# A two-layer diffusion trunk on eight cores: the first modulation and the input projection by chunks, its modulation weights in three groups, softmax sums partly on VectorE, exponentials over two tiles

## The chip, the cores and the metric

The kernel runs on the 8 cores of one Trainium2 chip. Each core works on one of the 8 batch elements and shares nothing with the others. The metric is device time of the slowest core, in microseconds (us). The profile is one execution, read on its slowest core, core 7.

## The reference

Two layers work on a latent stream of 2048 tokens and a context of 256 tokens, 2048 channels wide. In each layer:

- `mod = silu(c) @ w_mod + b_mod` gives six vectors of 2048 numbers: shift, scale and gate of the token mixing, then shift, scale and gate of the MLP. The context has its own set.
- `h = rms_norm(x) * (1 + scale) + shift`, then one projection to 2560 columns: 8 query heads, 2 key heads, 2 value heads (128 wide each) and 8 Fourier groups of 128. Queries and keys are RMS-normalised per head and rotated by position (the context's are not rotated).
- Attention: a latent query reads all 2304 keys, a context query the 256 context keys. Softmax is exponential over sum, with no maximum subtracted in this kernel. Beside it a 2-D Fourier transform of the Fourier groups and a 128x128 map each.
- Both groups are normalised, joined and projected (`w_out`); normalised again, gated and added to `x`.
- A gated MLP of width 5632 with a width-3 convolution, again normalised, gated and added.

The last layer needs only keys and values of the context.

## The kernel before, in words

Activations lie with channels on the partitions and tokens on the free axis, in five chunks (`CH`): four of 512 latent tokens and one of 256 context tokens. `hy[c]` holds the modulated input of chunk c as 16 tiles of 128 channels; a projection of 128 columns of one chunk (a "unit") is 16 matrix products into one PSUM bank. All work is recorded in program order by `Sched` and emitted once per engine: every engine, and every DMA queue (`sp` on SyncE, `pq` on GpSimd, `aq` on ScalarE), runs its list strictly in order, and an instruction with a wait holds up all that is behind it on its engine or queue. A queue has 12 transfers in flight at most. `Pipe.defer(n, fn)` puts work off by n units, and `Pipe.tick()` at the end of a unit runs what is due.

The order of a layer is: phase A (modulation of layer 0, projection), F (Fourier), T (attention), O (output projection), U (MLP up and convolution), D (MLP down, and in layer 0 the modulated input of the next layer, written to `HT` and loaded back by `load_h`).

Weights come from DRAM as float32 and are cast to bf16 by the `pq` transfers. `ModBG` computes `mod`: 96 items per layer, each a transfer of one `wmod` block (1 MB of float32) into one of a few slots and 16 matrix products of two columns each into bank 7. `step` computes the oldest item and issues the next load; since the load reuses a slot, the `pq` queue then stands until TensorE has passed that point. `evac_A` turns the first 32 items into shift and scale of the token mixing, `evac_B` the other 64 into the rest.

Phase A of layer 0 begins with `prologue` (32 items, then `evac_A`) and `modulate0`: nine blocks of 256 tokens, each loaded into one of two `xb` buffers, squared on ScalarE, summed over channels by 16 products with a matrix of ones, turned into 1/rms by two ScalarE instructions (`rstd`: Ln, Exp), multiplied on VectorE and modulated by 16 ScalarE instructions. After that come the units, column block by column block (`cbs`) over all chunks, with four weight slots `wqkf`; a block's weights are asked for when its first unit is recorded. After each unit of layer 0 one modulation item is done, and the remaining 64 are spread so. The value projection (18 tiles) stands at the end of the phase. With the last column block, while its queries are still under way, the phase also asks for `WOB`: the 16 blocks of `w_out` cast to bf16, DRAM to DRAM.

A query or key unit has three stages: the square (ScalarE), one unit later the sum by a product with ones, `rstd`, and the scaled copy `qn` (VectorE), one unit later the rotation: a product with a swap matrix, two multiplications and an addition on VectorE, and for queries the store `QK<-qo`. `qn` and `qo` have two buffers. Fourier groups are folded by small products (`f_fold`) and stored as `GCS`.

Phase F loads two tables, `tabC` and `tabS` (2.3 MB and 2 MB), in place of phase A's weight slots and rotation tables, and then the `GCS` blocks.

Phase T goes through pairs of heads. For each key tile of 128 and each of the two heads there are three products of 512 columns (scores, value sum, and sum of the exponentials by the ones matrix) and one ScalarE exponential of 512. After 18 tiles the reciprocal of the sum comes from Ln and Exp (`rd`), and VectorE multiplies (`ao`) and squares (`sqa`). `finish` normalises a chunk of 8 heads while the next one runs. The core of it:

```python
pv_step:  MM(ps[po], vt[...], p_, ...)            # value sum
          MM(ps[pd], ones_t, p_, i == 0, i == nk - 1)   # sum of exponentials
```

Of the kernel before, what the change touches and what calls it, by code (L numbers as in the profile page):

```python
# [251 lines left out]
def build_nc(nlayers=DEPTH):  # L252
# [49 lines left out]
    ps = [nc.alloc_psum_tensor(f"psb{i}", [128, 512], F32) for i in range(8)]  # L302

    def P(i):
        return ("ps", i)
# [52 lines left out]
    for t, d in ((ones_t, ones_d), (swp_t, swp_d), (cs_t, cs_d)):  # L358
        DMA("sp", t[:, :], d[:, :], [], [t.k()])
    for l in range(DEPTH):  # L360
        DMA("sp", qkn_t[l][:, :], qkn[l], [], [qkn_t[l].k()])
        DMA("sp", gy_t[l][:, :], gy[l], [], [gy_t[l].k()])
# [9 lines left out]
    class ModBG:  # L372
# [27 lines left out]
        def evac_B(self, l):  # L400
            m = modt[l]
            TT(m[:, 64:192], ps[7][:, 64:192], bm_t[l][:, 64:192], ALU.add, [P(7), bm_t[l].k()], [m.k("B")])
# [3 lines left out]
            TT(G2[l][:, :], m[:, 160:192], g2_t[l][3][:, :], ALU.mult, [m.k("B"), g2_t[l][3].k()], [G2[l].k()])  # L406
# [32 lines left out]
    def prologue():  # L439
        cc_t = at(131072, [128, 32], F32, "cc")  # L440
        DMA("sp", cc_t[:, :], cc[:, :], [], [cc_t.k()])
        ACT(silu_t[:, :], cc_t[:, :], AF.Silu, [cc_t.k()], [silu_t.k()])
        for l in range(nlayers):
            DMA("sp", bm_t[l][:, :], bmod2[l], [], [bm_t[l].k()])
            for i in range(4):
                DMA("sp", g2_t[l][i][:, :], g2[l, i], [], [g2_t[l][i].k()])
        modbg.setup([at(185728 + i * 4096, [128, 16, 128], BF16, "wm") for i in range(4)])
        modbg.plan(0, 0, 32, lambda: modbg.evac_A(0))
        modbg.flush()
        modbg.plan(0, 32, 96, lambda: modbg.evac_B(0))  # L450

    def modulate0(xb, sq):
        blocks = [(i * 256, 256, 0) for i in range(8)] + [(T, 256, 1)]
        for bi, (t0, n, s) in enumerate(blocks):
            x_ = xb[bi % len(xb)]
            DMA("sp", x_[:, :, :n], xt[:, :, t0:t0 + n], [], [x_.k()])
            ACT(sq[:, :, :n], x_[:, :, :n], AF.Square, [x_.k()], [sq.k()])
            for k in range(16):
                MM(ps[6][:, :n], ones_t[:, :], sq[:, k, :n], k == 0, k == 15, [sq.k(), ones_t.k()], [P(6)])
            ri = bi % 2  # L460
            rstd(6, n, 1.0 / D, ri)
            TT(x_[:, :, :n], x_[:, :, :n], rs_t[ri][:, :n].unsqueeze(1).broadcast_to([128, 16, n]), ALU.mult,
               [x_.k(), rs_t[ri].k()], [x_.k()])
            c = t0 // 512
            u0 = t0 - CH[c][0]
            for k in range(16):
                apply_mod(0, 0, A1, s, hy[c][:, k, u0:u0 + n], x_[:, k, :n], k, [x_.k()], [hy[c].k(k)])
            modbg.step(2)

# [4 lines left out]
    def phase_A(l):  # L474
        last = (l == DEPTH - 1)
        wb = [at(96256 + i * 4096, [128, 16, 128], BF16, "wqkf") for i in range(4)]
        o = 112640
        ropec = at(o, [128, T], F32, "ropec")
        ropes = at(o + 8192, [128, T], F32, "ropes")
        o += 16384  # L480
        sqh = [at(o + i * 1024, [128, 512], BF16, "sqh") for i in range(2)]
        qn = [at(o + 2048 + i * 1024, [128, 512], BF16, "qn") for i in range(2)]
        t1 = at(o + 4096, [128, 512], F32, "t1")
        t2 = at(o + 6144, [128, 512], F32, "t2")
        qo = [at(o + 8192 + i * 1024, [128, 512], BF16, "qo") for i in range(2)]
        o += 10240
        oxb = o
# [6 lines left out]
        wv_t = at(o + 34816, [128, 16, 256], BF16, "wv")  # L494
        if l == 0:
            prologue()
            xb = [at(oxb + i * 16384, [128, 16, 256], F32, "xb") for i in range(2)]
            sq = at(o + 34816 + 2048, [128, 16, 256], BF16, "sq")
            modulate0(xb, sq)
        def load_rope():  # L500
            DMA("sp", ropec[:, :], ropec_d[:, :], [], [ropec.k()])
            DMA("sp", ropes[:, :], ropes_d[:, :], [], [ropes.k()])

        def qk_stage2(i, pa, cb, kind, t0, n, is_ctx):
# [5 lines left out]
            if not is_ctx:  # L510
                dst, dtok = qn[b2][:, :n], qn[b2].k()
            elif kind == "q":
                dst, dtok = qo[b2][:, :n], qo[b2].k()
            else:
                dst, dtok = kT[:, cb - 8, t0:t0 + n], kT.k()
            STT(dst, ps[pa][:, :n], qkn_t[l][:, gcol:gcol + 1], rs_t[b2][:, :n], ALU.mult, ALU.mult,
                [P(pa), qkn_t[l].k(), rs_t[b2].k()], [dtok])
            if not is_ctx:
                pipe.defer(1, lambda: qk_stage3(i, cb, kind, t0, n))
            elif kind == "q":  # L520
                DMA("sp", QK[:, cb, t0:t0 + n], qo[b2][:, :n], [qo[b2].k()], [("QK", 4, cb)])

        def qk_stage3(i, cb, kind, t0, n):
            b2 = i % 2
            MM(ps[5][:, :n], swp_t[:, :], qn[b2][:, :n], True, True, [qn[b2].k(), swp_t.k()], [P(5)])
            TT(t1[:, :n], qn[b2][:, :n], ropec[:, t0:t0 + n], ALU.mult, [qn[b2].k(), ropec.k()], [t1.k()])
            TT(t2[:, :n], ps[5][:, :n], ropes[:, t0:t0 + n], ALU.mult, [P(5), ropes.k()], [t2.k()])
            if kind == "q":
                TT(qo[b2][:, :n], t1[:, :n], t2[:, :n], ALU.add, [t1.k(), t2.k()], [qo[b2].k()])
                DMA("sp", QK[:, cb, t0:t0 + n], qo[b2][:, :n], [qo[b2].k()], [("QK", t0 // 512, cb)])  # L530
            else:
                TT(kT[:, cb - 8, t0:t0 + n], t1[:, :n], t2[:, :n], ALU.add, [t1.k(), t2.k()], [kT.k()])
# [7 lines left out]
        def fold_tables():  # L540
            DMA("pq", w4_t[:, :, :], w4[l], [], [w4_t.k()])
# [36 lines left out]
        cbs = [8, 9] + list(range(10, 18)) + list(range(8))  # L578
        if l:
            cbs = [8, 9, 0, 1] + list(range(10, 18)) + list(range(2, 8))  # L580
        units = []
        first = cbs[:4] if l else []
        for part in ((0, 1, 2), (3, 4)):
            units += [(cb, c) for cb in first for c in part]
        units += [(cb, c) for cb in cbs[len(first):] for c in range(5)]
        wmap = {}
        for it, (cb, c) in enumerate(units):
# [3 lines left out]
            if is_ctx and last and kind != "k":  # L591
                continue
            if cb not in wmap:
                if cb == 10:
                    fold_tables()
                wmap[cb] = wb[len(wmap) % 4]
                DMA("pq", wmap[cb][:, :, :], wqkf[l, cb], [], [wmap[cb].k()])
                if cb == cbs[-1]:
                    DMA("pq", wv_t[:, :, :], wv[l], [], [wv_t.k()])
                    for dc in range(16):  # L600
                        DMA("pq", WOB[l, dc], wout[l, dc], [], [("WOB", l, dc)])
            w = wmap[cb]
            pa = it % 3
# [3 lines left out]
            if it == 0:  # L607
                load_rope()
            if l == 0:
                modbg.step(1)  # L610
            if kind in ("q", "k"):
                ACT(sqh[it % 2][:, :n], ps[pa][:, :n], AF.Square, [P(pa)], [sqh[it % 2].k()])
                pipe.defer(1, lambda i=it, pa=pa, cb=cb, kind=kind, t0=t0, n=n, is_ctx=is_ctx:
                           qk_stage2(i, pa, cb, kind, t0, n, is_ctx))
# [9 lines left out]
        for tt in range(18):  # L624
            c, u = tt // 4, (tt % 4) * 128
            vpa = (pa + 1 + tt) % 3
            for k in range(16):
                MM(ps[vpa][:, 0:256], hy[c][:, k, u:u + 128], wv_t[:, k, :], k == 0, k == 15,
                   [wv_t.k(), hy[c].k(k)], [P(vpa)])
            if tt % 2:  # L630
                pipe.tick()
            ACT(vt[:, tt, :], ps[vpa][:, 0:256], AF.Copy, [P(vpa)], [vt.k()], relax=True)
        pipe.flush()
        if l == 0:
            modbg.flush()
# [84 lines left out]
    def phase_T(l):  # L720
        last = (l == DEPTH - 1)
        o = 92160
        pT = [[at(o + (2 * w + i) * 1024, [128, 512], BF16, "pT") for i in range(2)] for w in range(2)]
        o = 112640
        ao = [at(o + i * 16384, [128, 8, 512], F32, "ao") for i in range(1)]
        o += 16384
        sqa = at(o, [128, 8, 512], BF16, "sqa")
        o += 8192
        rd = [at(o + i * 2048, [128, 512], F32, "rd") for i in range(2)]
        qT = [at(185728 + i * 8192, [128, 8, 512], BF16, "qT") for i in range(2)]  # L730
        scale = float(1.0 / np.sqrt(128.0))
        qchunks = [(c, list(range(18))) for c in range(4)]
# [512 lines left out]
```

How the kernel before makes its waits and increments, by code:

```python
                def body(eng):  # L210
                    for o in self.streams[sname]:
                        for d in o.waits:
                            if d.is_dma:
                                eng.wait_ge(dsems[d.eng][d.slot], d.slot_val)
                            else:
                                eng.wait_ge(sems[d.eng], d.sigcount)
                        ins = o.fn(eng)
                        if o.is_dma:
                            ins.then_inc(dsems[o.eng][o.slot], 16)
                        elif o.signal:
                            ins.then_inc(sems[o.eng], 1)
                    for d in final_ops:
                        if DMAQ[d.eng] == sname:
                            eng.wait_ge(dsems[d.eng][d.slot], d.slot_val)
```

## Time and profile before

| what | us |
|---|---|
| three runs, median (lowest, highest) | 7538.61 (7317.31, 8098.9) |
| the profiled execution, its own time | 7324.78 |
| its span on core 7 (first to last instruction) | 7323.2 |
| phase A of layer 0 (with V), to the first Fourier product | 903 |
| phase F, T, O, U, D of layer 0 | 105, 462, 380, 1445, 764 |
| phase A, F, T, O, U, D of layer 1 | 482, 102, 441, 385, 1215, 639 |

Over the span TensorE is busy 6313.8 us (86%), ScalarE 2372.5 (32%), VectorE 2054.6 (28%), GpSimd 681.0 (9%). The shares are averages over phases with different limits. The chain that ended last is 80% TensorE and 10% transfers. The eight cores have spans of 7264.1 to 7323.2 us and granted clocks of 0.937 to 0.943 of full speed.

### The profile page before, as it was taken

Reading aid. Unit: us, or ns where it says so; the run is one execution under the profiler, and the core shown is the slowest. Engines: PE = TensorE matmul, PEld = TensorE weight load, DVE = VectorE, ACT = ScalarE, POOL = GpSimd, SP = SyncE. Lnnn points to the kernel's source line nnn. Section 1 sums busy time; section 2 is a strip of 40 time slices with the busy share of each in tenths; the row PEclk is TensorE's granted clock in tenths of the full one; section 3 lists DMA queues with packets and bytes.
Section 4 is the critical chain, followed back from the end, with each engine's and each line's share of the span. In section 5 each row is a group of like instructions: output and inputs, shape, how many; then the busy total and the mean of one; then the engine's idle time right before and its main releaser. Section 6 shows DMA issues by size and latency. Waiting matters only on the chain.

```text
span 7323.2 us, 89318 instructions; the slowest of 8 cores (7264.1 to 7323.2 us)
## 1 busy us (share of the span) xinstructions
PE 6313.8 (86%) x33076; PEld 3035.0 (41%) x33076; DVE 2054.6 (28%) x2270; ACT 2372.5 (32%) x3702; POOL 681.0 (9%) x824
## 2 busy tenths in 40 slices
PE   1367689877999999989999696799789999998997
PEld 1234334333455555544445243333334444443443
DVE  0213231133333333330322333211243333330112
ACT  1512258745322222221223212586442222221111
POOL 1000000022100000000222100000230000000112
PEclk9688889998999999999999798899899999999999
DMA  8664610056556666326778444000564343335775
GB/s 154 133 111 88 120 43 12 15 185 207 117 109 112 117 114 112 75 50 206 260 243 251 132 73 111 30 18 30 192 171 79 64 79 71 72 72 166 226 228 170
DMA packets 325624, 882.34 MB, mean 120 GB/s; under 512 B 28496, under 2 KB 126672, under 8 KB 306896
## 3 DMA queue, kind: packets, MB, share of 16 engines
q0 software_dynamic: 71808, 358.12, 25.8%
q1 hardware_dynamic: 253392, 518.49, 22.6%
q8 instruction: 275, 4.51, 0.3%
q14 instruction: 149, 1.22, 0.1%
HBM read 1016.75 MB, written 200.02 MB: 166 GB/s over the span
## 4 chain that ended last, share of the span: by engine, by line
PE 80%; DMA 10%; DVE 4%; ACT 3%; issue 2%; SPq 1%; POOL 1%; ACTq 0%; DVEq 0%; POOLq 0%
PE psb L308 80%; DMA QK<-qo 2%; DMA wqkf<-wqkf 2%; DMA wo<-WOB 2%; DMA wm<-wmod 1%; DMA wdn<-WDB 1%; SPq L323 1%; ACT rs L311 1%; DVE ys L317 1%; DVE mixs L317 1%; POOL mixs L317 1%; DMA wmU<-wmod 1%; DVE xb L317 0%; ACT sq L311 0%; ACT rd L311 0%
## 5 line engine op out<-in xcount | busy, mean ns | idle before, releaser
L308 PE MATMUL psb<-ab,wdn 128*128 128x512 bf16 (+1 forms) x6336 | 1328.6, 369 | 82.6 <-DMA wdn<-WDB 82.4
L308 PEld LDWEIGHTS psb<-ab,wdn 128*128 128x128 bf16 x6336 | 621.9, 98 | 767.1 <-issue 99.8
L311 ACT ACTIVATE gbuf<-psb 128x512 f32<-128x512 f32 (+1 forms) x396 | 225.1, 569 | 1432.6 <-PE psb L308 1432.1
L311 ACT ACTIVATE pT<-psb 128x512 bf16<-128x512 f32 (+1 forms) x1168 | 625.6, 591 | 172.9 <-PE psb L308 172.8
L320 DVE CAST vbuf<-psb 128x512 bf16<-128x512 f32 (+1 forms) x396 | 260.7, 660 | 1409.1 <-PE psb L308 1409.1
L308 PE MATMUL psb<-hy__32_74,wup 128*128 128x512 bf16 x2816 | 627.0, 381 | 10.4 <-DMA wup<-wup 10.4
L308 PE MATMUL psb<-hy__35_77,wup 128*128 128x512 bf16 x2816 | 623.7, 380 | 0.0
L308 PE MATMUL psb<-hy__34_76,wup 128*128 128x512 bf16 x2816 | 622.4, 379 | 0.0
L308 PE MATMUL psb<-hy__33_75,wup 128*128 128x512 bf16 x2816 | 622.1, 379 | 0.0
L317 DVE TENSOR_TENSOR ys<-ys,rs 128x512 f32<-128x512 f32 (+1 forms) x144 | 230.5, 1671 | 1116.9 <-ACT rs L311 1116.9
L308 PE MATMUL psb<-pT,vt 128*128 128x512 bf16 (+1 forms) x1168 | 459.0, 393 | 74.7 <-ACT pT L311 68.3
L314 DVE SCALAR_TENSOR_TENSOR cbuf<-gbuf,cw,cbuf 128x2047 f32<-128x2047 f32 (+1 forms) x264 | 455.8, 1727 | 72.4 <-ACT cbuf L311 58.3
L308 PE MATMUL psb<-pT,ones 128*128 128x512 bf16 (+1 forms) x1168 | 458.7, 393 | 0.0
L308 PEld LDWEIGHTS psb<-hy__32_74,wup 128*128 128x128 bf16 x2816 | 276.5, 98 | 336.7 <-issue 16.9
L308 PEld LDWEIGHTS psb<-hy__35_77,wup 128*128 128x128 bf16 x2816 | 273.6, 98 | 325.5 <-issue 2.2
L308 PEld LDWEIGHTS psb<-hy__34_76,wup 128*128 128x128 bf16 x2816 | 273.3, 98 | 324.3
L308 PEld LDWEIGHTS psb<-hy__33_75,wup 128*128 128x128 bf16 x2816 | 272.6, 98 | 325.3
L311 ACT ACTIVATE sqd<-psb 128x512 bf16<-128x512 f32 (+1 forms) x144 | 82.1, 570 | 966.2 <-PE psb L308 966.2
L317 DVE TENSOR_TENSOR mixs<-mixs,rs 128x512 f32<-128x512 f32 (+1 forms) x288 | 243.5, 920 | 517.2 <-ACT rs L311 517.2
L308 PE MATMUL psb<-qT,kT 128*128 128x512 bf16 (+1 forms) x1168 | 354.2, 391 | 28.0 <-DMA qT<-QK 27.2
L317 POOL TENSOR_TENSOR mixs<-mixs,xr 128x512 f32<-128x512 f32 (+1 forms) x144 | 196.8, 1395 | 1893.4 <-DVE mixs L317 999.9
L317 POOL TENSOR_TENSOR xall<-ys,xall 128x512 f32<-128x512 f32 (+1 forms) x140 | 183.8, 1339 | 1163.2 <-DVE ys L317 1162.6
(149 smaller groups left out, 5990.6 us busy)
## 6 DMA issues: line engine op xcount, KB each, us to landing
wdn<-WDB SPq DMA_DIRECT2D x576, 352.0 KB, 4.1
wup<-wup POOLq DMA_DIRECT2D x88, 1024.0 KB, 8.7
wo<-WOB SPq DMA_DIRECT2D x144, 512.0 KB, 4.1
wm<-wmod POOLq DMA_DIRECT2D x96, 512.0 KB, 9.0
wmU<-wmod POOLq DMA_DIRECT2D x96, 512.0 KB, 6.3
WDB<-wdn POOLq DMA_DIRECT2D x32, 1408.0 KB, 16.0
ACTL<-ast SPq DMA_DIRECT2D x88, 384.0 KB, 3.2
ab<-ACTL SPq DMA_DIRECT2D x24, 1408.0 KB, 17.5
```

Source lines behind the costliest of these rows:

```text
L308: return S.op("pe", lambda e: e.matmul(out, lhsT, rhs, start=start, stop=stop), r, w)
L311: return S.op("act", lambda e: e.activation(out=out, in_=in_, func=func, **kw), r, w, relax=relax)
L314: return S.op("dve", lambda e: e.scalar_tensor_tensor(out=out, in0=in0, scalar=scalar, in1=in1, op0=op0, op1=op1), r, w, relax=relax)
L317: return S.op(eng, lambda e: e.tensor_tensor(out=out, in0=in0, in1=in1, op=op), r, w, relax=relax)
L320: return S.op("dve", lambda e: e.tensor_copy(out=out, in_=in_), r, w, relax=relax)
L323: return S.op(q, lambda e: e.dma_start(out=out, in_=in_), r, w)
```

## The change

Six things change; O, F and D keep their code.

1. **Startup and phase A of layer 0.** `prologue` and `modulate0` go. The constants that are not needed at once are loaded later or on ScalarE's queue. The first two blocks of x are squared and summed between the 32 modulation items. The other seven are prepared during the units (`xsq`, `xstat`, `xapply`), and half of the modulation is done by VectorE.
2. **Order of the units.** Eight weight slots instead of four. The first eight column blocks (2 keys, 6 queries) are done chunk by chunk, with the value tiles of the chunk behind them; then the other ten (8 Fourier groups, 2 queries) block by block, as before. The value projection is no longer the end of the phase. `WOB` is asked for after the last query block, with six Fourier groups to go.
3. **Pipeline of queries and keys.** Four PSUM banks for units instead of three, six `qn` buffers instead of two, the rotation put off by 2 units (layer 0) or 4 (layer 1) instead of 1.
4. **Modulation weights of layer 0 in three groups.** Items 0 to 31 at startup, 32 to 79 in phase T (`evac_B`), 80 to 95 in phase U (`evac_C`), ahead of layer 1's 96.
5. **Softmax sums.** Of the nine key-tile pairs of a head, the first five are added up on VectorE in float32 (`acc`), reduced to one tile, split into two bf16 tiles (`ahi`, `alo`) and given to two products with ones; the last four pairs go to products with ones as before.
6. **Attention loop.** One head at a time instead of two, two pairs of tiles ahead; one exponential over two PSUM banks (1024 columns). The first query tile no longer shares memory with phase F's buffers.

```diff
-    for t, d in ((ones_t, ones_d), (swp_t, swp_d), (cs_t, cs_d)):
-        DMA("sp", t[:, :], d[:, :], [], [t.k()])
-    ...
+    DMA("aq", ones_t[:, :], ones_d[:, :], [], [ones_t.k()])
 ...
+        wb += [at(185728 + i * 4096, [128, 16, 128], BF16, "wqkf") for i in range(4)]
+        qn = [at(a_, [128, 512], BF16, "qn") for a_ in (94208, 95232, 112640, 113664, 114688, 115712)]
+        PA = (0, 1, 2, 7 if l else 6)
 ...
-                pipe.defer(1, lambda: qk_stage3(i, cb, kind, t0, n))
+                pipe.defer(4 if l else 2, lambda: qk_stage3(i, cb, kind, c, t0, n))
 ...
+        P1 = [8, 9, 0, 1, 2, 3, 4, 5]
+        P2 = [10, 6, 11, 7, 12, 13, 14, 15, 16, 17]
+        order = P1 + P2
 ...
+            def xapply(b):
+                ...
+                for k in range(16):
+                    o_ = hy[c][:, k, u0:u0 + 256]
+                    if k % 2:
+                        apply_mod(0, 0, A1, s, o_, x_[:, k, :], k, [x_.k()], [hy[c].k(k)])
+                    else:
+                        j = k * 2 + s
+                        S.op("dve", lambda e, o_=o_, k=k, j=j: e.tensor_scalar(...))
+                xload(b + 2)
 ...
+            modbg.plan(0, 0, 32, lambda: None)
+            modbg.step(10)
+            xsq(0); xstat(0); xsq(1)
+            modbg.step(4)
+            xstat(1)
+            modbg.step(12)
+            load_w(); modbg.step(2); load_w(); modbg.step(2); load_w()
+            modbg.flush()
+            modbg.evac_A(0)
+            xapply(0); xapply(1)
+            ...
+            load_rope("sp")
+            for _ in range(5):
+                load_w()
+            DMA("pq", wv_t[:, :, :], wv[0], [], [wv_t.k()])
+            for c in range(5):
+                b0, b1 = 2 * c + 2, 2 * c + 3
+                for j in range(8):
+                    unit(j, c)
+                    if j == 2: xsq(b0)
+                    elif j == 3: xstat(b0)
+                    elif j == 5: xsq(b1); xapply(b0)
+                    elif j == 6: xstat(b1)
+                vunits(c, lambda: xapply(b1))        # c < 4
+        else:
+            for _ in range(8):
+                load_w()
+            for c in range(5):
+                for j in range(8):
+                    unit(j, c)
+                    ...
+                if c == 2: vunits(0); vunits(1); vunits(2)
+                elif c > 2: vunits(c)
+        DMA("pq", w4_t[:, :, :], w4[l], [], [w4_t.k()])
+        for _ in range(6):
+            load_w()
+        for j in range(8, 18):
+            if order[j] == 10:
+                pipe.defer(2, fold_tables)
+            for c in range(5):
+                unit(j, c)
+            if loaded[0] < 18:
+                load_w()
+                if loaded[0] == 18:
+                    for dc in range(16):
+                        DMA("pq", WOB[l, dc], wout[l, dc], [], [("WOB", l, dc)])
 ...
+        def s_step(idx):
+            ...
+            for u in range(2):
+                MM(ps[b + u][:, :n], kT[...], qT[qi % 2][:, h, :n], True, True, ...)
+            ACT(pT[idx % 4][:, :, :n], psall[:, b:b + 2, :n], AF.Exp, ...)
+        def pv_step(idx):
+            ...                                      # two value products
+            nd = ND if nj > ND else 0                # ND = 5
+            if j >= nd:
+                ...                                  # two products with ones into ps[6]
+            elif j == 1:
+                TT(a_, q_, p_, ALU.add, ...)
+            elif j > 1:
+                TT(a_, a_, p_, ALU.add, ...)
+            if nd and j == nd - 1:
+                TT(a_[:, 0, :], a_[:, 0, :], a_[:, 1, :], ALU.add, ...)
+                CP(hi_, a_[:, 0, :], ...)
+                TT(lo_, a_[:, 0, :], hi_, ALU.subtract, ...)
+            if nd and j == nj - 2:
+                for x_ in (ahi[hc % 2], alo[hc % 2]):
+                    MM(ps[6][:, :n], ones_t[:, :], x_[:, :n], False, False, ...)
+        for idx in range(N):
+            if idx + 2 < N:
+                s_step(idx + 2)
+            ...
+            pv_step(idx)
+            if j == nj - 1:
+                head_end(idx)                        # Ln, Exp, ao, sqa
+            ...
+            if not last and j % 4 == 3:
+                modbg.step(1)
 ...
-            modbg.plan(l + 1, 0, 96, lambda: (modbg.evac_A(l + 1), modbg.evac_B(l + 1)))
+            modbg.plan(l, 80, 96, lambda: modbg.evac_C(l))
+            modbg.plan(l + 1, 0, 96, lambda: (modbg.evac_A(l + 1), modbg.evac_B(l + 1), modbg.evac_C(l + 1)))
```

## Rows read from the trace of the kernel before

**Rows 1.** Stretches: us, busy of each engine, clock, DMA share, GB/s.
```profile
0.00:135.00 135.00, 21.11 (x528) 18.24 (x528) 0.48 (x3) 5.32 (x4) 19.43 (x40) 1.00 0.98 168
135.00:316.00 181.00, 31.95 (x352) 23.83 (x352) 39.82 (x9) 108.88 (x171) 7.93 (x15) 0.64 0.61 142
316.00:903.00 587.00, 402.46 (x2768) 220.12 (x2769) 158.91 (x244) 114.86 (x211) 42.10 (x81) 0.84 0.58 105
1008.00:1470.00 462.00, 415.56 (x1816) 179.13 (x1816) 70.70 (x112) 361.94 (x681) 0.00 (x0) 0.94 0.04 13
4059.00:4541.00 482.00, 354.42 (x1724) 174.42 (x1725) 171.02 (x256) 117.47 (x218) 41.84 (x72) 0.87 0.42 91
4643.00:5084.00 441.00, 405.60 (x1760) 173.23 (x1760) 58.98 (x88) 350.41 (x647) 0.00 (x0) 0.95 0.04 12
```

**Rows 2.** Waits of 316 to 868 and of 4044 to 4200: total, times, longest.
```profile
PE psb L308 <- DMA wqkf<-wqkf: 112.6, 9, 14.2
...
PE psb L308 <- ACT sqh L311: 15.4, 1, 15.4
```

**Rows 3.** The chain that ended last, phases A and T: start, length, what.
```profile
735.94 40.05 DMA QK<-qo
776.93 36.31 DMA QK<-qo
...
1064.89 25.20 PE psb L308 x108
...
1258.18 23.61 PE psb L308 x108
...
4383.59 41.24 DMA QK<-qo
```

**Rows 4.** Timeline of the startup: start, length, instruction, count, [idle before].
```profile
37.92 0.57 PE L308 MATMUL psb<-silu,wm 128*128 128x2 bf16 x16 [2.90 <-DMA wm<-wmod]
...
130.67 0.56 PE L308 MATMUL psb<-silu,wm 128*128 128x2 bf16 x16 [3.55 <-DMA wm<-wmod]
...
137.19 4.42 DVE L317 TENSOR_TENSOR xb<-xb,rs 128x4096 f32<-128x4096 f32 x1 [5.31 <-ACT rs L311]
141.71 7.97 ACT L311 ACTIVATE hy__32_74<-xb,modt,A 128x256 bf16<-128x256 f32 x16 [4.62 <-DVE xb L317]
149.58 3.60 ACT L311 ACTIVATE sq<-xb 128x4096 bf16<-128x4096 f32 x1
```

**Rows 5.** Timeline of two units of phase A, layer 0.
```profile
355.87 0.54 PE L308 MATMUL psb<-silu,wm 128*128 128x2 bf16 x16
356.27 3.61 PE L308 MATMUL psb<-hy__33_75,wqkf 128*128 128x512 bf16 x16
```

**Rows 6.** Timeline of the attention, layer 0.
```profile
1194.98 0.59 PE L308 MATMUL psb<-qT,kT 128*128 128x512 bf16 x2
1195.51 1.08 ACT L311 ACTIVATE pT<-psb 128x512 bf16<-128x512 f32 x2 [0.21 <-PE psb L308]
...
1198.61 0.60 ACT L311 ACTIVATE rd<-psb 128x512 f32<-128x512 f32 x1 [0.72 <-PE psb L308]
1200.03 0.69 DVE L317 TENSOR_TENSOR ao<-psb,rd 128x512 f32<-128x512 f32 x1 [24.68 <-ACT rd L311]
1200.82 0.69 DVE L317 TENSOR_TENSOR sqa<-ao 128x512 bf16<-128x512 f32 x1
1201.43 0.68 DVE L317 TENSOR_TENSOR ao<-psb,rd 128x512 f32<-128x512 f32 x1
```

**Rows 7.** Timeline at the start of phase F, layer 0, and phase T, layer 1.
```profile
876.43 0.33 SPq L323 DMA_DIRECT2D tabC<-dftc  x1
893.43 18.60 SPq L323 DMA_DIRECT2D gcs<-GCS  x6
...
4643.46 1.87 PE L308 MATMUL psb<-qT,kT 128*128 128x512 bf16 x4 [18.98 <-DMA qT<-QK]
```

**Rows 8.** The page's groups: busy, mean ns of one, idle before.
```profile
L317 DVE TENSOR_TENSOR ys<-ys,rs 128x512 f32<-128x512 f32 (+1 forms) x144 | 230.5, 1671 | 1116.9 <-ACT rs L311 1116.9
```

More of the change, by code:

```diff
@@ L301, in build_nc @@
     top = [lo]
-    ps = [nc.alloc_psum_tensor(f"psb{i}", [128, 512], F32) for i in range(8)]
+    psall = nc.alloc_psum_tensor("psb", [128, 8, 512], F32)
+    ps = [psall[:, i, :] for i in range(8)]
     def P(i):
@@ L437, in apply_mod @@
             scale=Avec[l][:, k * 2 + s:k * 2 + s + 1], bias=m[:, sh_off + k * 2 + s:sh_off + k * 2 + s + 1])
[L439 to L468, printed above, removed]
     def load_h(c):
@@ L576, in f_rest, with load_w, unit @@
                 DMA("sp", GCX[:, g, :], gst[b2][:, GX:GW], [gst[b2].k()], [("GCX", g)])
[L578 to L587, printed above, removed]
+        P1 = [8, 9, 0, 1, 2, 3, 4, 5]
+        P2 = [10, 6, 11, 7, 12, 13, 14, 15, 16, 17]
+        order = P1 + P2
+        loaded = [0]
+        def load_w():
+            j = loaded[0]
+            loaded[0] += 1
+            DMA("pq", wb[j % 8][:, :, :], wqkf[l, order[j]], [], [wb[j % 8].k()])
+        ucount = [0]
+        qcount = [0]
+        def unit(j, c):
+            cb = order[j]
             t0, n = CH[c]
@@ L591, in phase_A @@
             if is_ctx and last and kind != "k":
[L592 to L603, printed above, removed]
+                return
+            w = wb[j % 8]
+            pa = PA[ucount[0] % 4]
+            ucount[0] += 1
             for k in range(16):
@@ L623, in phase_A, with vunits @@
                     pipe.defer(4, lambda g=g: f_rest(g))
[L624 to L632, printed above, removed]
+        def vunits(c, mid=None):
+            for tt in range(4 * c, min(4 * c + 4, 18)):
+                u = (tt % 4) * 128
+                pa = PA[ucount[0] % 4]
+                ucount[0] += 1
+                for k in range(16):
+                    MM(ps[pa][:, 0:256], hy[c][:, k, u:u + 128], wv_t[:, k, :], k == 0, k == 15,
+                       [wv_t.k(), hy[c].k(k)], [P(pa)])
+                if tt % 2:
+                    pipe.tick()
+                ACT(vt[:, tt, :], ps[pa][:, 0:256], AF.Copy, [P(pa)], [vt.k()], relax=True)
+                if tt % 4 == 1 and mid is not None:
+                    mid()
@@ new lines, in head_end @@
+        def head_end(idx):
+            qi, h, j, nj, st_, hc = steps[idx]
+            c = qchunks[qi][0]
+            n = CH[c][1]
+            po = 4 + hc % 2
+            r_ = rd[hc % 2]
+            ACT(r_[:, :n], ps[6][:, :n], AF.Ln, [P(6)], [r_.k()])
+            ACT(r_[:, :n], r_[:, :n], AF.Exp, [r_.k()], [r_.k()], scale=-1.0)
+            TT(ao[:, h, :n], ps[po][:, :n], r_[:, :n], ALU.mult, [P(po), r_.k()], [ao.k(h)])
+            TT(sqa[:, h, :n], ao[:, h, :n], ao[:, h, :n], ALU.mult, [ao.k(h)], [sqa.k(h)])
@@ L797, in phase_T @@
-        fin()
+        for idx in range(N):
+            if idx + 2 < N:
+                s_step(idx + 2)
+            qi, h, j, nj, st_, hc = steps[idx]
+            if fin is not None and nj == 1:
+                finish(*fin)
+                fin = None
+            pv_step(idx)
+            if j == nj - 1:
+                head_end(idx)
+                if h == 7:
+                    c = qchunks[qi][0]
+                    fin = (c, CH[c][1])
+            if fin is not None and (idx == N - 1 or (h == 0 and j == 2)):
+                finish(*fin)
+                fin = None
+            if not last and j % 4 == 3:
+                modbg.step(1)
@@ L799, in build_nc @@
+        if not last:
+            modbg.flush()
     WUPO = 174784
```

275 lines of the change are left out of this document (171 added, 104 removed).

## The prediction, made before the changed kernel ran

> **What bounds the kernel now.** I read the stretches by phase first, then the waits, the chain and the timeline of the phases that change. The stretches [rows 1] show where TensorE, the bound by its 86% of the span, isn't at work. In the first 135 us it is busy 21 us with the DMA engines at 0.98: bytes set this stretch. From 135 to 316 it is busy 32 us while nine blocks of x pass one after another, 181/9 = 20.1 us each; the startup rows [rows 4] show the steps of one, multiplication, modulation, square, each begun when the last is done. From 316 to 903 it works 402 of 587 us, in layer 1's phase A 354 of 482. The waits say on what [rows 2]: 112.6 us on `wqkf` weights, nine times, since each block is asked for late and stands in GpSimd's queue behind modulation loads. The chain names the other half [rows 3]: transfers `QK<-qo` of 40.05, 36.31 and 41.24 us, just when `WOB` is being cast; `qo` has two buffers, so VectorE stands and TensorE behind it. Both attention phases are TensorE's, 0.9 busy [rows 1].
>
> The sum is made against the profiled execution's own 7324.8 us (span 7323.2). That is 2.8% below the median of the three runs shown and beside the lowest, 7317.3; my time is for such an execution.
>
> **Unit costs.** A product of 512 columns takes 23.61/108 = 0.219 us [rows 3]; a unit of 16 is 3.5 us (the row has 3.61 with its drain [rows 5]), a context unit or value tile 1.75, half. A modulation item is 0.54 us of TensorE [rows 5], and at startup 92.75/26 = 3.57 us of DMA (items 5 to 31, first and last in [rows 4]).
>
> **Phase A, layer 0: 903 becomes 584.**
> Startup: three more 1 MB weights come before the last items, 3 x 3.57 = 10.7 us; `cc` goes first in its queue, and about 6 us of idle start go (bounds 0 and 15). The modulation ends at 131 + 11 - 6 = 136, the first unit begins when block 0 is modulated, half on each engine: half of 7.97 [rows 4], so about 141.
> Chunks: 8 units of 3.5 + 0.44 (ones and swap), four value tiles (7.0), two statistics of 1.75: 42 us, four times, and 18 for the context: 186. Beside them in a chunk VectorE has two multiplications of 4.42, eight units of four instructions (0.61 to 0.79 each [rows 6], 21 us) and 16 half modulations, about 36 us; ScalarE two squares of 3.60, 16 modulations of 0.5 [rows 4] and eight units of 1.95, about 34. So the x work is hidden, but without room: I charge 5 us of late `hy` per chunk, 20 in all (bounds 0 and 140, rival 3).
> First chunk: five weights, `wv` (2 MB), two x blocks and the rotation tables are asked for together, about 13 MB, 46 us at 3.57 us per MB; SyncE has the tables behind both x loads. VectorE's first rotation waits for them, and the scaled copies behind it free the banks: TensorE can do six units, 24 us of these, before it stands. Charge 22 (bounds 0 and 30).
> Second part: eight Fourier groups of 4 x 3.5 + 1.75 + 2.0 for folds, two query blocks of 17.6, tables 1: 178. Weights are six blocks ahead, and no modulation load is in that queue, so the 112.6 us of waits go. `WOB` now runs under Fourier groups; their `GCS` stores can be as late as the `QK` stores are now, about 40 us, against the 25 us until a `gst` buffer is used again. Charge 10 (bounds 0 and 40); the 76 us of layer 0's `QK` waits go.
> The end: phase F's tables take the place of weight slots that are now read by the last unit, and no value projection covers them. From `tabC` asked to `gcs` asked are 17.0 us [rows 7], plus 4 to land and 6 of last folds: 27, new and uncovered.
> 141 + 186 + 20 + 22 + 178 + 10 + 27 = 584: **319 saved**.
>
> **Phase A, layer 1: 482 becomes 373.** 72 units (252), two context units (3.5), 18 value tiles (31.5), ones and swaps (18), folds (15): 320. The first weight needs 6 us as now; I keep the 15.4 us in which TensorE waits for a square behind the MLP's tail on ScalarE [rows 2] and charge 10 for `WOB`. No small table is waited for here, so F's load costs 22. 6 + 320 + 15 + 10 + 22 = 373: **109 saved** (bounds 60 and 135).
>
> **Attention.** Removed: 18 - 10 = 8 products with ones per head. Per head TensorE has 46 x 0.219 = 10.1 us, ScalarE nine exponentials of 1024. Two of 512 take 1.08 [rows 6]; between that and a long square's slope, (3.60 - 0.60)/3584 per element, I take 0.97: 8.7, with Ln and Exp 10.0. Now a head takes 441/32 = 13.8 [rows 1].
> But the change makes a circle through VectorE's queue. After a head's last product come 0.53 us to ScalarE and 1.42 for Ln and Exp until `ao` starts [rows 6]; then, in order, `ao` to `sqa` 0.79, `sqa` to the next 0.61, four additions over 1024 that wait for each other, and fold, split and difference. Two-tile additions are not in the trace: from 0.69 at 512 and 4.42 at 4096 they are 1.22, with 0.10 between dependent ones 1.32 (bounds 0.79, the dependent pair of [rows 6], and 1.67 [rows 8]). That is 0.79 + 0.61 + 5.28 + 3 x 0.79 = 9.05 us until `alo`; TensorE must have it before the last pair: six more products, 1.31. Circle: 0.53 + 1.42 + 9.05 + 1.31 = 12.3 us per head, longer than either engine's sum. What is late next is thus VectorE. `finish` puts eight multiplications in that queue, 6.5 us, three times.
> Layer 1: 32 x 12.3 + 20 = 414 of 441, **27 saved**. Layer 0: 414 + 21 for the context heads (462 - 441, as now) + 24 items falling inside the circle, 13 (as many fall where TensorE waits anyway): 448 of 462, **14 saved**. Query tiles can load before F's normalisation is done; TensorE waits 18.98 us for one now [rows 7], but VectorE is busy with that normalisation, so I take 5 per layer: **10 saved**. In phase U 16 more items cost 16 x 0.54: **9 lost**. The 48 loads in T find the DMA engines at 0.04.
>
> Sum: 319 + 109 + 27 + 14 + 10 - 9 = 470; 7325 - 470 = **6855 us**.
>
> **Rivals.**
> 1. *Attention runs at its engines' rate.* If additions come at 0.79, the circle is 10.2, and TensorE's 10.1 bounds: 2.2 x 64 = 141 less, **6714**. For: the ones products fall to ten of 18. Against: float32 on VectorE grows with length in [rows 4, 6].
> 2. *The clock falls in each head.* Of two equal head pairs one takes 25.20 us and one 23.61 [rows 3]: after the pair's wait TensorE ran some products at its lower level, 1.2 GHz. The circle has a wait in every head: 1.6 x 64 = 102 more, **6957**. Against: the granted clock is 0.94 and 0.95 in T, with such waits once per pair. The Trainium skill, page "TensorE: Matmul & The Clock Gate", section on psum-queue depth-cycling, has TensorE idling briefly between groups of products and its clock then swinging between both levels; by that rule this rival, not the forecast, is the time; the trace, at 0.94, bears it out in part.
> 3. *The x work isn't hidden.* If ScalarE's and VectorE's queues, in order, leave each of the seven later blocks its 20.1 us: 141 instead of 20, **6976**.
> 4. *Slower than before.* GpSimd's company stretches VectorE's chain: `ys` takes 1671 ns [rows 8] where the like takes 690, 2.42 times. Then the chain is 21.9 and a head 25.2: 12.9 x 64 = 826 more, **7681**. It decides from 19.6 us per head (470/64 over the 12.3), a chain stretched 1.8 times. Against: GpSimd computes nothing in T and issues only 48 loads, in layer 0.
> 5. *The change doesn't do what it says:* phase A of layer 0 stays bound by transfers. But 64 of the 96 modulation blocks, 64 MB, leave the phase, so I give it only what is in the charges.
>
> **How the numbers follow.** Forecast 0.50 (6800 to 6930 by its bounds), rival 1 0.20, rival 2 0.12, rival 3 0.13, rival 4 0.02, others 0.03. The range, 6700 to 7040, takes in rivals 1 to 3 and leaves out their sums. A measurement here can tell about 2%, 147 us, from no change: faster 0.94, same 0.04, slower 0.02.
>
> **What would show it.** First Fourier product near 584 us, and in layer 1 some 109 us less from the end of D; no `wqkf` wait after the first chunk and no `QK` wait; a wait for `tabC` or `gcs` of 15 to 25 us at both starts of F. In T, TensorE waiting for `alo` once per head, and 12.3 us from Ln to Ln; additions near 1.22. It is wrong if a chunk takes over 60 us, if heads come at 10 or at 14, or if O, U or D differ by more than 15 us.

## Result: faster by 4%, about two thirds of the gain forecast

The changed kernel takes 7017.67 us (median of four runs, 7012.59 to 7329.72), the kernel before beside it on the same chip 7429.24 us (7317.31 to 8098.9). Ratio 0.9587, interval 0.9559 to 0.9614. Executions in which some cores were granted a lower clock are left out of every ratio here, and they pull some medians up; where too few others were left, no ratio is given. The profiled execution took 7012.59 us, 312.2 less than the 7324.8 of before. Forecast was 470 less: 6855 us, with 6700 to 7040 as the range.

Set beside each other by the starts of the phases (first product of each), the two profiled executions differ so:

| term of the sum | forecast, us | measured, us |
|---|---|---|
| layer 0, modulation until the first unit | 141 | 142.1 |
| layer 0, five chunks | 228 | 246.7 |
| layer 0, Fourier groups and two query blocks | 188 | 277.7 |
| layer 0, tables of F | 27 | 26.3 |
| **layer 0, first product of F** | **584** (319 saved) | **692.8** (210.9 saved) |
| **phase A, layer 1** | **373** (109 saved) | **410.9** (62.8 saved) |
| F and T, layer 0 | 19 saved | 16.5 saved |
| F and T, layer 1 | 32 saved | 21.9 saved |
| O, U, D, layer 0 | 9 lost | 8.7 lost |
| O, U, D, layer 1 | 0 | 8.7 saved |

Of the 158 us that are missing, 108 are in phase A of layer 0, 46 in that of layer 1. (Layer 1's 373 counts about 6 us ahead of the first unit that 410.9 leaves out; before, its phase A took 473.7 counted in that way. By first products, O, U and D of layer 1 before took 317, 1244 and 678 us, not 385, 1215 and 639; their sum is the same.)

**Profile after.** The stretches that answer to [rows 1], in the same columns (us, then busy time of TensorE, its weight loads, VectorE, ScalarE and GpSimd, granted clock of TensorE as a share of 2.4 GHz, DMA share, GB/s):

```profile
0.00:142.00 142.00, 24.73 (x544) 20.51 (x544) 12.33 (x15) 14.72 (x16) 22.07 (x45) 0.70 0.96 168
142.00:389.00 247.00, 200.52 (x1113) 112.51 (x1114) 139.08 (x205) 135.05 (x226) 4.75 (x9) 0.93 0.43 110
389.00:693.00 304.00, 186.56 (x975) 96.58 (x974) 65.58 (x105) 41.28 (x74) 8.79 (x18) 0.81 0.42 79
793.00:1243.00 450.00, 376.91 (x2329) 165.87 (x2328) 289.23 (x351) 332.86 (x386) 23.29 (x45) 0.98 0.37 67
3846.00:4257.00 411.00, 331.73 (x1712) 169.32 (x1713) 165.65 (x256) 117.36 (x216) 38.13 (x64) 0.91 0.45 101
4345.00:4781.00 436.00, 354.06 (x1506) 140.53 (x1505) 283.85 (x336) 323.55 (x363) 0.00 (x0) 0.97 0.04 13
```

The startup is bound by bytes, as before (0.96). The chunks run at 200.5 of 247 us of TensorE; the stretch behind them, meant to be TensorE's, has 186.6 of 304. What stands there shows the chain of waits (start, length, what; the last lines are of layer 1), the answer to [rows 3]:

```profile
369.60 8.83 DMA QK<-qo
379.22 8.72 DMA QK<-qo
...
432.28 48.56 DMA QK<-qo
481.78 32.19 DMA QK<-qo
...
667.45 15.69 DMA tabc<-dftcc
684.37 8.06 DMA gcs<-GCS
...
4075.53 42.96 DMA QK<-qo
```

The `QK` stores that cost 40.05, 36.31 and 41.24 us in [rows 3] are still there, 48.56, 32.19 and 42.96 us long. The order on GpSimd's own queue says why (timeline of GpSimd, 400 to 460 us):

```profile
407.29 0.53 POOL L324 DMA_DIRECT2D wqkf<-wqkf  x1 [31.02 <-PE psb L309]
429.16 0.53 POOL L324 DMA_DIRECT2D wqkf<-wqkf  x1 [21.34 <-PE psb L309]
429.68 5.30 POOL L324 DMA_DIRECT2D WOB<-wout  x11
436.57 0.49 POOL L324 DMA_DIRECT2D WOB<-wout  x1 [1.59 <-DMA wqkf<-wqkf]
```

In the code the casts of `WOB` stand behind block j = 11, the last query block. GpSimd does not wait for block 11, though. The one thing it waits for ahead of them is the buffer of the 18th weight, which is free when block j = 9 is done. At 429.68 it has that weight asked for and sends the casts off, with block 11's stores still to come. The DMA part of the page for 430 to 515 us:

```profile
q0 software_dynamic: 656, 8.91, 94.4%
q1 hardware_dynamic: 576, 0.52, 2.0%
...
WOB<-wout POOLq DMA_DIRECT2D x16, 512.0 KB, 45.0
QK<-qo SPq DMA_DIRECT2D x3, 128.0 KB, 48.6
```

(Packets, MB and share of 16 engines; below, KB each and median us to landing.) GpSimd's queue holds the engines for 94.4% of their time, and a store of 128 KB from SyncE's queue lands after 48.6 us. The trace's records of single packets show how: from 438.6 to 480.9 us the 16 engines move 144 packets of 32 KB for the casts, 4.76 us each in the median, and between them, in small groups, 256 packets of 1 KB for the two stores in flight (`QK` and `GCX`), about 0.05 us each. Nine cast packets per engine are 42.8 us, about the whole of that time. The Trainium skill, page "DMA: Bandwidth & Descriptors", section "Queues, rings and completion order", has each DMA engine take turns between queues packet by packet, and this trace agrees. The turns are equal in number and not in length: a cast's turn is 32 KB, a store's about 2 KB.

TensorE's own waits, 142 to 693 us (total, times, longest), the answer to [rows 2]:

```profile
PE psb L309 <- DVE qo L315: 77.1, 4, 70.3
PE psb L309 <- DMA gcs<-GCS: 31.3, 1, 31.3
PE psb L309 <- ACT sqx L312: 21.6, 7, 10.4
PE psb L309 <- DVE t L318: 15.4, 6, 2.9
```

and 3846 to 4257:

```profile
PE psb L309 <- DVE fR L321: 36.4, 2, 35.1
PE psb L309 <- DMA gcs<-GCS: 18.3, 1, 18.3
PE psb L309 <- ACT sqh L312: 9.8, 2, 9.3
...
PE psb L309 <- DMA wqkf<-wqkf: 8.0, 1, 8.0
```

The 112.6 us of `wqkf` waits are gone in layer 0. In layer 1 the same late store goes by another name: VectorE stands in front of `qo`, the copy `fR` is behind it in VectorE's order, and TensorE is told to wait for `fR`. A wait names the instruction that came last, not what held that instruction up. (The wait for `gcs` in layer 0, 31.3 us, is longer than the 15 to 25 that the prediction named as a sign.)

**A head of attention.** VectorE and ScalarE over one head of layer 1, the answer to [rows 6]:

```profile
4503.55 1.92 ACT L312 ACTIVATE pT<-psb 128x1024 bf16<-128x1024 f32 x2
4503.75 0.69 DVE L318 TENSOR_TENSOR ao<-psb,rd 128x512 f32<-128x512 f32 x1 [3.44 <-ACT rd L312]
4504.55 0.69 DVE L318 TENSOR_TENSOR sqa<-ao 128x512 bf16<-128x512 f32 x1
4505.15 1.22 DVE L318 TENSOR_TENSOR acc<-pT,pT 128x1024 f32<-128x1024 bf16 x1
4506.47 3.91 ACT L312 ACTIVATE pT<-psb 128x1024 bf16<-128x1024 f32 x4 [0.99 <-DVE acc L318]
4506.55 1.22 DVE L318 TENSOR_TENSOR acc<-acc,pT 128x1024 f32<-128x1024 f32 x1 [0.17 <-DVE acc L318]
...
4512.00 0.69 DVE L318 TENSOR_TENSOR alo<-acc,ahi 128x512 bf16<-128x512 f32 x1
...
4516.13 0.69 DVE L318 TENSOR_TENSOR ao<-psb,rd 128x512 f32<-128x512 f32 x1 [3.44 <-ACT rd L312]
```

From `ao` to `ao` are 12.38 us; 12.3 were forecast. The addition over two tiles takes 1.22 as estimated, and 1.39 to 1.40 from one to the next (1.32 estimated). But TensorE hardly waits for `alo` in layer 1's phase T (total, times, longest):

```profile
PE psb L309 <- ACT pT L312: 78.2, 67, 6.2
...
PE psb L309 <- DVE alo L318: 1.5, 4, 0.4
```

The line at 4506.47 shows what stands in the way: an exponential waits for the first addition, since there are four `pT` buffers, and that addition is the last reader of the one it must overwrite.

### The profile page after: what moved, and what is told of

Same layout as the page of the kernel before. It is cut to its first block, busy times and chain, and to the rows that moved or that the text cites. A ratio compares the mean times of both kernels' runs of the same rounds, so it can differ in the third digit from the quotient of the medians.

```text
span 7011.1 us, 87234 instructions; the slowest of 8 cores (6971.2 to 7011.1 us)
## 1 busy us (share of the span) xinstructions
PE 6166.3 (88%) x32564; PEld 2959.3 (42%) x32564; DVE 2502.0 (36%) x2792; ACT 2278.5 (32%) x3046; POOL 678.0 (10%) x824
## 4 chain that ended last, share of the span: by engine, by line
PE 75%; DMA 9%; DVE 7%; ACT 4%; issue 2%; SPq 1%; POOL 1%; another core or an unknown queue 0%; DVEq 0%; ACTq 0%; POOLq 0%
PE psb L309 75%; DMA QK<-qo 2%; ACT pT L312 2%; DVE acc L318 2%; DMA wo<-WOB 1%; ACT rd L312 1%; SPq L324 1%; DMA wm<-wmod 1%; DMA wmU<-wmod 1%; POOL mixs L318 1%; DMA wdn<-WDB 1%; DVE ys L318 1%; DVE mixs L318 1%; DVE ao L318 1%; DVE sqa L318 1%
## 5 line engine op out<-in xcount | busy, mean ns | idle before, releaser
L312 ACT ACTIVATE pT<-psb 128x1024 bf16<-128x1024 f32 (+1 forms) x584 | 572.9, 1015 | 208.4 <-DVE acc L318 118.0
L309 PE MATMUL psb<-pT,vt 128*128 128x512 bf16 (+1 forms) x1168 | 351.5, 383 | 6.4 <-DVE ao L318 6.3
L312 ACT ACTIVATE cbuf<-gbuf,cbt,cw 128x2048 f32<-128x2048 f32 (+1 forms) x132 | 210.9, 1598 | 228.7 <-DVE cbuf L315 220.8
## 6 DMA issues: line engine op xcount, KB each, us to landing
WDB<-wdn POOLq DMA_DIRECT2D x32, 1408.0 KB, 16.5
ab<-ACTL SPq DMA_DIRECT2D x24, 1408.0 KB, 16.5
```

What stands on the lines that cost most here:

```text
L309: return S.op("pe", lambda e: e.matmul(out, lhsT, rhs, start=start, stop=stop), r, w)
L312: return S.op("act", lambda e: e.activation(out=out, in_=in_, func=func, **kw), r, w, relax=relax)
```

## Experiments

All are told against their own profiled executions; "phase A" ends with the first product of F. The changed kernel is "after".

**1. The casts of `WOB` later.** Two things could make the `QK` stores late: the casts beside them, or the stores themselves. The casts are asked for at the start of T, once the first query tile has landed:

```
 phase_A:
-                if loaded[0] == 18:
-                    for dc in range(16):
-                        DMA("pq", WOB[l, dc], wout[l, dc], [], [("WOB", l, dc)])
 phase_T, after load_q(0):
+        for dc in range(16):
+            DMA("pq", WOB[l, dc], wout[l, dc], [qT[0].k()], [("WOB", l, dc)])
```

> The changed kernel, with the casts of w_out (WOB) asked for in phase T, behind the first query tile, instead of behind the last weight load of phase A. Theory (the casts start when the tenth column block is done, not the twelfth, so the second query block's stores still wait on them): the waits of TensorE for qo, 70 us in layer 0 and 35 to 40 in layer 1, go, and with them the late GCS stores: 7014 becomes 6890 to 6920, a ratio to the kernel before of 0.942 to 0.946. Rival (the stores are slow for another reason, weights or x blocks in the queues): the 70 and 36 us stay, no change within 15 us. Second rival (the casts only move their cost): T, O or the modulation loads in T grow by as much.

Measured: ratio 0.9489 (0.9468 to 0.9509), profiled 6945.85 us. Phase A falls by 70.5 us in layer 0 (550.7 to 480.2 from the first unit) and by 45.3 in layer 1 (410.9 to 365.6): the casts are the cause. In the DMA rows of 430 to 515 us eight stores of 128 KB now land after 1.7 us in the median:

```profile
QK<-qo SPq DMA_DIRECT2D x8, 128.0 KB, 1.7
```

The whole is 26 us above the range expected, since the second rival is right in part: T of layer 0 gives 30.8 back (450.2 to 481.0), from one wait, shown by TensorE's waits of that phase:

```profile
PE psb L309 <- DMA wmT<-wmod: 29.6, 1, 29.6
```

and GpSimd's timeline:

```profile
701.85 5.76 POOL L324 DMA_DIRECT2D WOB<-wout  x12 [268.07 <-DMA qT<-QK]
...
730.25 0.56 POOL L324 DMA_DIRECT2D wmT<-wmod  x1 [4.66 <-DVE acc L318]
```

The modulation weights of T stand behind the casts in the same queue; the first is asked for only at 730.25.

**2. The casts under the Fourier groups, where the forecast had put them.** Asked for behind block j = 12, and held until block 11's stores have landed:

```
-                if loaded[0] == 18:
+            if j == 12:
                     for dc in range(16):
-                        DMA("pq", WOB[l, dc], wout[l, dc], [], [("WOB", l, dc)])
+                        DMA("pq", WOB[l, dc], wout[l, dc], [("QK", c_, 7) for c_ in range(5)], [("WOB", l, dc)])
```

> The changed kernel, with the casts of w_out held until the last store of query head 7 has landed, so that they run beside the last five Fourier groups and the loads of phase F. Theory: the qo waits go as in the run beside it, but each GCS store takes about 40 us beside the casts and a gst buffer is needed again after 25, and the tables of F load beside the rest of the casts: 10 to 40 us per layer are given back, 6930 to 6980. Rival (GCS stores are not hurt): the same time as with the casts in phase T.

Measured: 7599.6 us median, lowest 6984.46, and no ratio. The stage is read on core 5 (granted clock 0.955): the first product of F comes at 653.3, against 692.8 after and 622.3 in experiment 1. The chain there (start, length, what):

```profile
508.02 31.88 DMA GCS<-gst
```

So casts under Fourier groups make a `GCS` store late instead, by 31.9 us, and TensorE's longest wait is 29.3 for `fR`. The forecast charged 10 for that, with 40 as its upper bound; even with the casts where it thought them, this term would have been some 20 short. The rival (`GCS` stores are not hurt) is refuted.

**3. No sums on VectorE in layer 1** (`ND = 0 if last else 5`; the sum of squares then goes to bank 7).

> The changed kernel with all softmax sums of layer 1 back on TensorE (18 products with ones per head, none of the additions on VectorE), layer 0 as it is; exponentials over two tiles and the loop over single heads stay. Theory of the circle through VectorE (12.3 us per head): without it a head is TensorE's 54 products, 11.8, plus a short wait for the sum's bank, 12.1: attention of layer 1 changes by -10 us, within 15, so the sums on VectorE gain nothing. Rival (TensorE bounds the head and the sums pay): a head grows by eight products, 1.75 us, and layer 1 by 56 us.

Measured: ratio 0.9541 (0.9524 to 0.9558), profiled 6982.84 us. T of layer 1 falls from 435.8 to 395.0. My 10 us were far too few: heads come every 11.9 us, which is 54 products of 0.22, and a change of chunk costs 1.9 us over a head (13.8 against 11.9), where after has 7 to 8 (19.2 to 20.6 against 12.4). That is not the other bank's doing: experiments 4 and 6 keep bank 6 and have 13.8 there too, with fewer additions in VectorE's queue. For this layer, the part of the change that moves sums to VectorE costs 41 us; what T gained over before came from the other parts.

**4. Three pairs on VectorE instead of five** (`ND = 3`).

> The changed kernel with three of nine pairs added up on VectorE instead of five. Theory of the circle: it loses two additions of 1.39 us and falls to 9.6 us, below TensorE's 50 products, 10.9; a head takes 11.0 to 11.4 and both layers together lose 65 to 90 us: 6925 to 6950, ratio 0.946 to 0.950. Rival (TensorE's products bound the head already): four more products per head cost 0.9 us, 56 us in all, 7070.

Measured: 7241.68 us median, lowest 6994.16 (profiled), no ratio. T falls by 10.4 us in layer 0 and 14.2 in layer 1, far less than expected. Heads of layer 1 take 12.58 us, no less than with five pairs; what fell is the change of chunk, 13.8 us where after has 19.2 to 20.6. If the circle through `alo` alone set the head, two additions fewer would have taken 2.8 us from it; so another of about the same length stands beside it. ScalarE still waits 38.5 us for `acc` (62.2 in after), which points to the `pT` buffers.

**5. Eight `pT` buffers, five pairs.**

```
-        pT = [at(92160 + i * 2048, [128, 2, 512], BF16, "pT") for i in range(4)]
+        pT = [at(92160 + i * 2048 if i < 4 else 165888 + i * 2048, [128, 2, 512], BF16, "pT") for i in range(8)]
...
-            ACT(pT[idx % 4][:, :, :n], ...
+            ACT(pT[idx % 8][:, :, :n], ...
```

> The kernel after with eight pT buffers in place of four; five pairs of tiles per head are still summed on VectorE. The theory of the prediction says that the circle through VectorE to alo sets the head: 9.10 + 0.53 + 1.41 + 1.29 = 12.3 us, whatever the number of pT buffers. Then the waits of TensorE change their name (the 69.6 us for pT become waits for alo of about 40 to 70 us in layer 1) and the time doesn't: T of layer 1 430 to 437 us (435.8 after), the whole 7000 to 7015 us. The rival theory, that the exponential which reuses the first pT buffer is all that binds, expects heads near the sum of TensorE's products, 46 x 0.219 = 10.1 us, T of layer 1 near 345, the whole near 6850.

Measured: ratio 0.9603 (0.9562 to 0.9644), profiled 7027.52 us; T of layer 1 436.0 against 435.8, steady heads 12.4 us. TensorE's waits in T of layer 1:

```profile
PE psb L309 <- ACT pT L312: 36.8, 35, 5.4
PE psb L309 <- DVE ahi L321: 28.9, 31, 4.3
PE psb L309 <- DVE alo L318: 13.2, 31, 0.8
```

With the buffers out of the way the head stays as it was, and TensorE now waits once per head for the split pair of `ahi` and `alo`, 42 us in all; ScalarE's waits for `acc` are down to 1.7. That is the forecast's circle, at its forecast length. It was real; it was only not the one that the trace of after names.

**6. Eight `pT` buffers, three pairs.**

> Eight pT buffers and three pairs per head on VectorE instead of five. With four buffers the same three pairs took 12.58 us per head. Theory (two circles of nearly equal length, one through the pT buffers and one through alo): both are now opened, the circle through alo is 12.3 - 2 x 1.39 = 9.6 us, and TensorE's 50 products of 0.219 us set the head: 11.0 us; T of layer 1 about 375 us (435.8 after), T of layer 0 about 390 (450.2), the whole 6880 to 6900. Rival: the circle is elsewhere (the one bank of sums, ScalarE's queue) and heads stay at 12.4 to 12.6 us, the whole 6990 to 7015.

Measured: ratio 0.952 (0.9479 to 0.9561), profiled 6967.72 us. T of layer 1 falls to 400.8 (375 expected), of layer 0 to 428.6 (390 expected); heads take 11.9 us in layer 1, and in layer 0, with the modulation items, 12.7 where after has 12.8. Opening one circle alone gave nothing (experiment 5) or little (experiment 4); both together give 0.5 us per head in layer 1 and the cheaper change of chunk in both. The 11.0 expected is not reached. VectorE is out of it, as ScalarE's and TensorE's timeline of a head's beginning shows:

```profile
4519.34 0.59 ACT L312 ACTIVATE rd<-psb 128x512 f32<-128x512 f32 x1
4520.02 0.63 ACT L312 ACTIVATE rd<-rd 128x512 f32<-128x512 f32 x1
4520.56 3.78 ACT L312 ACTIVATE pT<-psb 128x1024 bf16<-128x1024 f32 x4
...
4521.71 0.59 PE L309 MATMUL psb<-qT,kT 128*128 128x512 bf16 x2 [0.91 <-ACT pT L312]
```

Ln and Exp of the head stand in ScalarE's queue ahead of the next exponential. Scores run only two pairs of banks ahead, so TensorE waits 0.91 us there. That this pause is the whole of the missing 0.9 us is read from the trace; no run took it away with the rest unchanged. In experiment 3, where each pair of tiles has six products, TensorE waits for `pT` once in the whole phase (2.5 us).

**7. The kernel before, with only the casts moved** to the start of T as in experiment 1.

> The kernel before with only the place of the WOB casts changed: asked for in phase T, after the first query tile, in both layers. Theory: the waits for QK<-qo (three of about 40 us in phase A of layer 0 and two in layer 1) are caused by the casts beside them and go: phase A 60 to 80 us shorter in layer 0 and 40 to 75 in layer 1, about 7320 - 130 = 7190 us (7170 to 7220). Rival: stores to QK are late by themselves, or weights are late then: the whole 7290 to 7325.

Measured: profiled 7226.86 us, against 7324.8 in the profile of before: 98 less, and no ratio. Phase A falls by 56 us in layer 0 (first unit to first product of F, 587.6 to 531.9) and by 47 in layer 1 (473.7 to 426.3). In layer 0 VectorE waits for one `QK` store, 7.0 us, where it had waited 50.2 and 15.3 in all. This move is independent of the change and was there to be had all along. In layer 0 it brings less than the 76 us of the two late stores of [rows 3], for VectorE had stood only 65.5 us for them, of which 58.5 go; the `wqkf` waits stay as they are: 113.0 us, nine times.

**8. A version from what the runs point to.** One cast of `WOB` per head in T, behind that head's squares, so that none stands in front of a row of modulation weights; eight `pT` buffers; three pairs; and the small tables of F behind the first four `gcs` loads.

```
 phase_T, head_end:
+            if hc < 16:
+                DMA("pq", WOB[l, hc], wout[l, hc], [sqa.k(h)], [("WOB", l, hc)])
 phase_F, behind each gcs load:
+                if not last and kc == 0 and g == 3:
+                    load_c()
```

> A version put together from what the runs so far point to: the kernel after with one WOB cast per head of phase T, asked for when the head's output is squared (heads 0 to 15), eight pT buffers, three pairs per head on VectorE, and the small tables of phase F asked for behind the first four gcs loads. Theory: phase A 70 us shorter in layer 0 and 45 in layer 1 (as with the casts at the start of T), without the 30 us that TensorE then waited for a modulation weight behind the casts; T 60 us shorter in each layer; 12 us less before F in layer 0. 7012 - 70 - 45 - 120 - 12 = 6765 us, 6740 to 6810. Rival: T gains nothing from buffers and pairs: 6880 to 6900.

Measured: ratio 0.9367 (0.9338 to 0.9396), profiled 6866.51 us: 146 below the profiled execution of after, whose ratio is 0.9587, and 57 above the range expected. Its stretches, phases A and T of layers 0 and 1 (columns as above):

```profile
141.00:619.00 478.00, 386.03 (x2087) 208.73 (x2088) 204.81 (x311) 176.15 (x300) 5.81 (x11) 0.92 0.33 87
719.00:1147.00 428.00, 388.81 (x2457) 179.25 (x2456) 210.79 (x287) 333.98 (x387) 32.70 (x62) 0.99 0.54 91
3771.00:4137.00 366.00, 325.88 (x1711) 167.53 (x1712) 165.88 (x256) 116.95 (x216) 30.61 (x48) 0.96 0.33 90
4225.00:4625.00 400.00, 363.48 (x1634) 155.88 (x1633) 205.49 (x272) 323.12 (x362) 7.81 (x16) 0.99 0.17 35
```

Phase A is 73.0 and 44.9 us shorter; the casts' 70 and 45 came, of the 12 for the small tables 6 (from `tabC` asked to the first product 20.0 us, 26.3 after). And the wait for modulation weights in T is gone, with the DMA share there up from 0.37 to 0.54. T is 22.1 and 35.8 us shorter, not 60 each. Phase O is 20.6 and 7.8 longer; how much of that is this kernel's can't be told, as two kernels with the same layer 0 (after, and experiment 3) already differ by 13.5 in it. The chain of waits in T of layer 1 shows a head as it now is:

```profile
4502.41 1.02 ACT pT L312
4503.43 0.14 issue
4503.56 10.59 PE psb L309 x48
...
4514.32 1.01 ACT pT L312
```

10.59 us of products, then one exponential that TensorE waits for: 11.91 from one to the next, and VectorE nowhere. This version keeps three pairs on VectorE; with none, experiment 3 had layer 1's T at 395.0 us, below the 400.0 here. The two were not put together.

## Why the prediction was right in direction and wrong in size

**The step that failed:** "`WOB` now runs under Fourier groups [...] the 76 us of layer 0's `QK` waits go", and in layer 1 the charge of 10 for `WOB`. I took the place of the casts from the program, where they stand behind block 11, and not from the queue that issues them. Eight weight buffers in place of four let GpSimd run further ahead of TensorE, to the end of block 9, so the casts fell on block 11's stores again. Experiment 1 sizes it: 70.5 and 45.3 us, 116 where 20 were charged. These 96 are the larger part of the 154 missing in both phases A.

**Chunks of layer 0: 228 forecast, 246.7 measured.** The x work is hidden about as charged. In the first chunk TensorE waits 10.4 us for a square whose block of x is still loading and 4.2 for `t` behind the tables: 14.6, where 22 were charged. After it, squares cost 11.2 us and `t`, at the ends of chunks, 8.2: 19.4, where 20 were charged for late `hy`. Rival 3 is refuted. TensorE's own time is 200.5 us instead of 186, at a granted clock of 0.93 where the unit costs were taken at full rate (186/0.93 = 200), and at the end of the loop two stores of 64 KB, 8.83 and 8.72 us, are late, beside eight weight loads that GpSimd issues between 362 and 376; TensorE loses 6.8 us by them.

**Second part:** 188 forecast, 277.7 measured; without the casts (experiment 1) it is 207.8, against the 178 that stood there without the charge for them. Of these 30, 9 are TensorE's own products (187 us at a granted clock of 0.95 from 390 to 600 us), 15 are waits, for `gst`, `fR` and `t` 7.2, 3.1 and 2.8, and 5 lie between the last product and the request for `tabC`. In layer 1 phase A without the casts is 365.6, where 357 were forecast from the first unit on; TensorE's own time is 327 instead of 320.

**Startup and tables of F** came out as reckoned: 142.1 for 141, and 26.3 for 27, with SyncE's second `tabc` load held until the first has landed. The 26.3 are made up otherwise, 17.9 until `gcs` is asked for and 8.4 until the first product, for 17, 4 and 6 of folds; that the sum fits is in part luck.

**Attention.** The head was right, 12.4 us in layer 1 and 12.8 in layer 0 for 12.3 and the modulation items, and it is VectorE's additions that make it (experiments 3 and 5). Rival 1 is refuted: additions come at 1.22 us, not at 0.79. The sign that I named, a wait for `alo` in each head, did not appear, because I had seen one circle of two: with the step from `acc` to a reused `pT` the other has the same length, by chance, and so cost no time. Layer 1 lost 22 against its 414: its first `ao` comes 26.6 us after the first product, not 12.4, since VectorE still has F's normalisation (its first addition starts 12.9 us after that product), and the three changes of chunk cost 7.2, 6.8 and 8.2, 22 where 20 were charged. F of layer 1 became 16.6 us shorter for the same reason, as T now starts before that work is done, so the two together miss by 10.

**Rival 2, the clock.** TensorE waits about 1 us twice in each head, and between 4500 and 4530 us, over two heads, its granted clock is 1.00, that is 2.4 GHz; over the whole phase 0.97, before 0.95. It fell to 1.2 GHz only for some microseconds at the start of the phase and at the three changes of chunk (mean 0.89, 0.89 and 0.81 in 4465 to 4480, 4570 to 4585 and 4675 to 4690 us; at the first of them TensorE had just waited 4.08 us). The rival is refuted. The Trainium skill, page "TensorE: Matmul & The Clock Gate", section "A second HAM failure mode: psum-queue depth-cycling", would have had the clock swing between its two levels with the short waits of each head; this trace does not agree.

**Rival 4** is refuted too: with 45 transfers issued by GpSimd in T of layer 0, VectorE's head is 12.8 us, not 25. (The 1671 ns of [rows 8] is a mean over 410 to 4900; the median was 946.) **Rival 5** holds only in part: phase A of layer 0 is bound by transfers at its worst point, but by the 16 casts and not by the modulation.

## What to carry to other kernels

To place a transfer in time, read the waits that stand before it in the queue that issues it, not its line in the program: a deeper prefetch moves everything behind it earlier. When a chain through one engine is opened, look for a second one of the same length, above all through a reused buffer; here each remedy alone gave little or nothing, and the two together gave more. And a small store is worth keeping apart from large casting copies: 128 KB took 1.7 us alone and 32 to 49 beside them.

## What was not expected of the hardware

Stores of 128 KB from SyncE's queue take 48.6 us beside GpSimd's casts, at a share of 94.4% for GpSimd's queue, and 1.7 us without. The two queues take turns, but a cast's packet of 32 KB lasts 4.76 us and a store's of 1 KB about 0.05. Whether casts in smaller packets would hold the stores up less was not tried. Beside eight weight loads stores of 64 KB take 8.8 us, where without them they took 1.5; no run took the loads away. Where the casts go, the lateness goes with them: in experiment 2 it is a `GCS` store that takes 31.9 us.
